# Replanning the instruction order of a four-layer streaming encoder: other durations in the planner, nine two-chunk x buffers, a held output projection, reordered first loads

**Trace summary.** The page is one execution under the profiler, slowest core; times in us unless marked ns, Lnnn a source line. Parts: engine busy times, 40 slices in busy tenths (PEclk is TensorE's granted clock), DMA queues, the critical chain, the costliest instruction groups (busy, mean ns, idle before and its releaser), DMA issues.

```text
span 3300.7 us, 64709 instructions; the slowest of 8 cores (3290.5 to 3300.7 us)
## 1 busy us (share of the span) xinstructions
PE 3136.8 (95%) x25368; PEld 2359.5 (71%) x25368; DVE 1321.6 (40%) x2366; ACT 1240.2 (38%) x1818; POOL 461.0 (14%) x860
## 2 busy tenths in 40 slices
PE   5699999999999999997997999999999999999999
PEld 3477776777777677775775768777776777768767
DVE  3543525345351534524334254352524435253321
ACT  5434425243441434333343143432524344253410
POOL 0111111111111111111110111111111111111111
PEclk9799999999999999998998999999999999999999
DMA  5896878868687786868767877687777868778685
GB/s 121 127 154 101 138 118 127 129 103 139 98 138 120 119 132 99 138 109 162 122 118 136 128 118 130 97 137 114 124 129 111 136 98 136 118 123 133 115 140 102
DMA packets 152984, 407.55 MB, mean 123 GB/s; under 512 B 29424, under 2 KB 42864, under 8 KB 152688
## 3 DMA queue, kind: packets, MB, share of 16 engines
q0 software_dynamic: 127360, 378.59, 72.8%
q1 hardware_dynamic: 25328, 24.82, 2.7%
HBM read 768.73 MB, written 14.20 MB: 237 GB/s over the span
## 4 chain that ended last, share of the span: by engine, by line
PE 84%; DVE 5%; DMA 4%; ACT 3%; issue 3%; DVEq 0%; SPq 0%; ACTq 0%
PE ps L459 79%; PE ps L461 5%; DVE xa L477 2%; DMA yT<-x 2%; DMA x<-xT 1%; ACT sq L528 1%; DVE sqs L473 1%; ACT rs L468 1%; ACT pT L468 1%; DMA gtab_sb<-gtab 0%; DVE mx L477 0%; DMA o_mk<-mk_f 0%; ACT den L468 0%; DVE den L473 0%; DVE x L473 0%
## 5 line engine op out<-in xcount | busy, mean ns | idle before, releaser
L459 PE MATMUL ps<-mx,w 128*128 128x288 bf16 x13312 | 1666.4, 288 | 19.6 <-DVE mx L477 9.9
L459 PEld LDWEIGHTS ps<-mx,w 128*128 128x128 bf16 x13312 | 1308.8, 98 | 362.3 <-issue 25.5
L468 ACT ACTIVATE rs<-ps 128x576 f32<-128x576 f32 x544 | 352.9, 651 | 1191.2 <-PE ps L459 1187.9
L459 PE MATMUL ps<-act,w 128*128 128x288 bf16 x5632 | 731.9, 286 | 0.0
L473 DVE TENSOR_TENSOR act<-ps,rs 128x576 bf16<-128x576 f32 x352 | 266.7, 758 | 1053.4 <-PE ps L459 1046.1
L459 PEld LDWEIGHTS ps<-act,w 128*128 128x128 bf16 x5632 | 534.8, 98 | 194.0 <-issue 63.4
L109 POOL DMA_DIRECT2D w<-WA x536 | 284.6, 532 | 1771.0 <-PE ps L459 1769.8
L459 PE MATMUL ps<-xa,w 128*128 128x288 bf16 x3328 | 462.7, 290 | 42.4 <-DVE xa L477 41.9
L459 PEld LDWEIGHTS ps<-xa,w 128*128 128x128 bf16 x3328 | 328.7, 99 | 149.1 <-issue 64.7
L528 ACT ACTIVATE sq<-x 128x1152 f32<-128x1152 f32 x128 | 146.5, 1161 | 500.6 <-DVE x L473 433.7
L473 DVE TENSOR_TENSOR x<-ps,x 128x288 f32<-128x288 f32 (+1 forms) x384 | 211.4, 555 | 255.2 <-PE ps L459 248.9
(11 more groups left out here) (99 smaller groups left out, 1326.4 us busy)
## 6 DMA issues: line engine op xcount, KB each, us to landing
w<-WA POOLq DMA_DIRECT2D x536, 512.0 KB, 7.6
w<-WD POOLq DMA_DIRECT2D x256, 352.0 KB, 4.7
x<-xT SPq DMA_DIRECT2D x32, 288.0 KB, 12.1
yT<-x SPq DMA_DIRECT2D x32, 288.0 KB, 8.1
mkcTs<-mkcT POOLq DMA_DIRECT2D x16, 128.0 KB, 3.6
mvcs<-mvc POOLq DMA_DIRECT2D x16, 128.0 KB, 4.5
memT_sb<-memT SPq DMA_DIRECT2D x1, 1024.0 KB, 27.0
o_mk<-mk_f SPq DMA_DIRECT2D x8, 128.0 KB, 8.9
```

The lines of the kernel that those rows point to most:

```text
L459: fn = lambda e: e.matmul(real(out), real(lhsT), real(rhs), start=first, stop=last)
L468: fn = lambda e: e.activation(out=real(out), in_=real(in_), func=func, scale=scale, bias=bias)
```

**Starting point.**

- time, median of 3 (us): 3303.1 (3301.35 to 3628.34)
- the profiled execution's own time / its span (us): 3302.3 / 3300.7
- spans of the 8 cores (us): 3290.5 to 3300.7
- mean granted TensorE clock of the cores: 0.979 to 0.981
- TensorE busy: 3136.8 us, 95% (25,368 matmuls)
- VectorE / ScalarE busy: 40% / 38%
- chain of waits: TensorE / VectorE / DMA / ScalarE / issue: 84 / 5 / 4 / 3 / 3%
- 128x128 times 128x288 matmul from mx, mean: 288 ns

**Reference program.**

```python
def layer(x, mem_k, mem_v, cache_k, cache_v, conv_state, ...):
    u = rms_norm(x, attn_norm_g) @ w_in                  # 1024 -> 1792
    q, k, v, cb, cc, cx, mq = jnp.split(u, SPLIT_IDX, axis=-1)
    q, k = rms_norm(q, q_norm_g), rms_norm(k, k_norm_g)  # per head of 64
    a = window_attention(q, k, v, sinks)                 # own 64-chunk and the two before it
    cy = cb * causal_conv(cc * cx, conv_state, conv_w)
    mo = memory_attention(rms_norm(mq, mq_norm_g), mem_k, mem_v)
    mix = concat([rms_norm(a), rms_norm(cy), rms_norm(mo)])
    h = x + mix @ w_out                                  # 1024 -> 1024
    gate, up = jnp.split(rms_norm(h, ffn_norm_g) @ w_gate_up, 2, axis=-1)
    return h + (silu(gate) * up) @ w_down                # 1024 -> 2816 -> 1024
# once per layer, for the prompt:
mk, mv = jnp.split(rms_norm(mem, mem_norm_g) @ w_mem_kv, 2, axis=-1)   # 256 tokens
mk = rms_norm(mk, mk_norm_g)
```

**Change tried.** Four parts. The planner's costs of ScalarE and VectorE operations and of hand-overs between engines get other values (a fixed drain per engine becomes a latency per pair of engines), and operations that empty PSUM get a lead of 200. x is no longer two buffers of eight chunks but nine of two chunks, taken from a pool; the loads of groups 2 and 3 are a stream of their own that runs beside the last-layer down projection. The output projection of a step depends on chunk 7 of the x that the down projection of the step before writes. At the start, gtab and x of group 0 are loaded first with two weight tiles, the other weight tiles of the first heads wait for x, the cache loads come later, and the memory keys and values become one stream for the norm and one for each layer, with lower priority numbers (earlier) than the heads. One sqh and one stg buffer go.

```diff
-    DRAIN = {"pe": 190.0, "act": 60.0, "dve": 60.0, "pool": 100.0, "sp": 0.0}
+    LAT = {("pe", "act"): 310.0, ("pe", "dve"): 300.0, ("act", "pe"): 145.0, ("dve", "pe"): 145.0, ("act", "dve"): 100.0,
+           ("dve", "act"): 95.0, ("act", "act"): 90.0, ("dve", "dve"): 130.0, ("pe", "pe"): 0.0}
...
     def ready(self, eng, reads, writes):
-        t = 0.0
+        t, lat = 0.0, self.LAT
         for k in reads:
             k = solid(k)
-            a, e = self.wt.get(k, (0.0, None))
-            if a > t and not (e == eng == "pe"):
-                t = a
+            if k in self.wt:
+                a, e = self.wt[k]
...
-                vis = t + self.DRAIN[eng]
+                vis = t
...
-                                could.append(((t + LEAN * st.prio, pi), op, st, t))
+                                could.append(((t + LEAN * st.prio - op.lead, pi), op, st, t))
...
-            self.pr[v.pool, v.idx] = max(self.pr[v.pool, v.idx], vis)
+            self.pr[v.pool, v.idx] = max(self.pr[v.pool, v.idx], vis + 150.0)
             v.refs -= 1
             if not v.refs:
                 self.free[v.pool].append(v.idx)
-                stream.held[v.pool] -= 1
+                v.own.held[v.pool] -= 1
...
-        W = Weave(S, {"U": 4, "sq": 2, "sqs": 3, "sqh": 2, "rs": 4, "pT": 4, "den": 2, "stg": 3, "ptl": 2, "w": NW})
+        W = Weave(S, {"U": 4, "sq": 2, "sqs": 3, "sqh": 1, "rs": 4, "pT": 4, "den": 2, "stg": 2, "ptl": 2, "w": NW, "x": NX})
...
-        x = [sb("x%d" % i, [128, 8, T], F32) for i in range(2)]
+        xp = [sb("x%d" % i, [128, 2, T], F32) for i in range(NX)]
...
+        xv = [[V("x") for _ in range(4)] for _ in range(NG)]
+        for v in [v for vs in xv for v in vs]:
+            v.refs = 1
+
+        def xc(g, c, n=1):
+
+            v = xv[g][c // 2]
+            return lambda: xp[v.idx][:, c % 2, :] if n == 1 else xp[v.idx][:]
+
+        def xk(g, *cs):
+            return [("x", xv[g][c // 2], c % 2, si) for c in cs for si in range(2)]
+
 
 
         def mm(out, lhsT, rhs, first, last, reads, wkey, n, inc, tp=None, cost=None):
...
+            base = 170 if "ps" in [k[0] for k in reads] else 207
             tab = {AF.Ln: "exp", AF.Exp: "exp", AF.Silu: "silu"}.get(func)
-            return Op("act", [(fn, reads, writes, True, 130 + 0.833 * n, None)], tab=tab)
+            return Op("act", [(fn, reads, writes, True, base + 0.833 * n, None)], tab=tab)
...
-                               100 + 1.045 * n, None)])
+                               155 + 1.045 * n, None)])
...
+        def soon(op, ns=EVAC):
+
+            op.lead = ns
+            return op
...
                     w = src.shape[-1]
-                    yield o_dma("pool", lambda v=v, w=w: wb[v.idx][:, 0:w], src, ("ld_w%d", v), w * 512, reads=self.reads,
+                    yield o_dma("pool", lambda v=v, w=w: wb[v.idx][:, 0:w], src, ("ld_w%d", v), w * 512, reads=self.reads if i > 1 else (),
                                 writes=[("w", v)], before=["wq"])
...
-        def s_heads(g, l):
-
-            yield from cache_loads(g, l)
-            tiles = Tiles([WA[l, t] for t in (0, 1, 2, 6)])
+        def s_heads(g, l, late=()):
+
+            tiles = Tiles([WA[l, t] for t in (0, 1, 2, 6)], late)
...
             yield from block_pair(tiles, to_uq(4), [("uq", 4)])
+            yield from cache_loads(g, l)
             for c in range(4, 6):
...
-        def s_out(g, l):
-
-            xb = g % 2
+        def s_out(g, l, hold):
+
             tiles = Tiles([WA[l, 9 + t] for t in range(4)])
             for c in range(8):
                 if c % 2 == 0:
                     wv, wkey, loads = tiles.next(8)
                     yield from loads
                 u = V("U")
-                yield from gemm_unit(u, wv, wkey, 128 * (c % 2), mx, "mx")
-                o = halves(x[xb][:, c, :])
-                yield o_tt(o, u2(u, H), o, ALU.add, T, [bk(u, 0), bk(u, 1), ("x", xb, c, 0), ("x", xb, c, 1)],
-                           [("x", xb, c, 0), ("x", xb, c, 1)])
-            yield from xnorm(xb, l, 8, mx, "mx")
+                yield from gemm_unit(u, wv, wkey, 128 * (c % 2), mx, "mx", hold)
+                o = lambda c=c: halves(xc(g, c)())
+                yield soon(o_tt(o, u2(u, H), o, ALU.add, T, [bk(u, 0), bk(u, 1)] + xk(g, c), xk(g, c)))
+            yield from xnorm(g, l, 8, mx, "mx")
 
         def s_up(g, l):
...
                 if l == L - 1:
-                    yield o_dma("sp", yT[g, 128 * c:128 * c + 128, :], x[xb][:, c, :], "st_y%d" % c, 294912,
-                                reads=[("x", xb, c, 0), ("x", xb, c, 1)])
-                    if c > 0 and g + 2 < NG:
-                        yield load_x(g + 2, c - 1)
-            if l == L - 1 and g + 2 < NG:
-                yield load_x(g + 2, 7)
-
-        def load_x(g, c, reads=()):
-            return o_dma("sp", x[g % 2][:, c, :], xT_in[g, 128 * c:128 * c + 128, :], "ld_x%d%d" % (g % 2, c), 294912, reads=reads,
-                         writes=[("x", g % 2, c, 0), ("x", g % 2, c, 1)])
+                    yield o_dma("sp", yT[g, 128 * c:128 * c + 128, :], xc(g, c), "st_y%d" % c, 294912, reads=xk(g, c))
+
+        def s_x(g):
+            for c in range(8):
+                yield o_dma("sp", xc(g, c), xT_in[g, 128 * c:128 * c + 128, :], ("ld_x%%d_%d" % (c % 2), xv[g][c // 2]), 294912,
+                            writes=xk(g, c))
 
         def cache_loads(g, l):
             for k, ap, src, n in (("kcT", kcT[:], kcT_in[l, g], 65536), ("vc", vc[:], vc_in[l, g], 65536),
...
-        def s_mem():
+        def s_memn():
 
             m = "memreg"
-            landed = [("x", 0, c, 0) for c in range(8)]
-            yield o_dma("sp", memT[:], memT_in.rearrange("(c p) t -> p c t", p=128), "ld_mem", 1048576, reads=landed, writes=["memT"])
-            for c in range(8):
-                yield load_x(1, c, reads=landed)
-            tiles = Tiles([WA[l, t] for l in range(L) for t in (7, 8)], reads=landed)
             u = V("U")
...
+        def s_mem(l):
+
+            m = "memreg"
+            tiles = Tiles([WA[l, t] for t in (7, 8)])
...
-        def first_x():
-            for c in range(8):
-                yield load_x(0, c)
+        def first_loads():
             yield o_dma("sp", gtab[:], gtab_in, "ld_gtab", 94208, writes=["gtab"])
+            yield from s_x(0)
+            yield o_dma("sp", memT[:], memT_in.rearrange("(c p) t -> p c t", p=128), "ld_mem", 1048576, writes=["memT"])
             yield o_dma("sp", cv[:], cv_in, "ld_cv", 32768, writes=["cv"])
-            for l in range(L):
-                yield o_act(esink[:, 4 * l:4 * l + 4], gcol(l, 42, 4), AF.Exp, 4, ["gtab"], ["esink"])
+            yield from s_x(1)
 
         def copies():
             for l in range(L):
@@ -981,20 +996,31 @@
                     yield o_dma("sp", o_ks[l, s, :, 0:64], kcT_in[l, s, :, 64:128], "st_d2d", 32768)
                     yield o_dma("sp", o_vs[l, s, 0:64, :], vc_in[l, s, 64:128, :], "st_d2d", 32768)
 
-        first = Stream(first_x(), 4, 0)
+        def sinks():
+            for l in range(L):
+                yield o_act(esink[:, 4 * l:4 * l + 4], gcol(l, 42, 4), AF.Exp, 4, ["gtab"], ["esink"])
+
+        def front(s, late=()):
+            g, l = seq[s]
+            return [Stream(s_norm(g, l), 12, 1.5), Stream(s_heads(g, l, late), 16, 3, U=2), Stream(s_conv(g, l), 12, 4, U=2)]
+
+        first = Stream(first_loads(), 4, 0)
         W.run([first], [first], "exp")
-
-        def front(s):
-            g, l = seq[s]
-            return [Stream(s_norm(g, l), 12, 1.5), Stream(s_heads(g, l), 16, 3, U=2), Stream(s_conv(g, l), 12, 4, U=2)]
-
-        lead = front(0) + [Stream(s_mem(), 10, 4, U=1)]
+        lead = front(0, xk(0, 7)) + [Stream(s_memn(), 10, 1.8)]
+        lead += [Stream(s_mem(l), 16, 1.9 + 0.2 * l, U=2 if l == 0 else 1) for l in range(L)] + [Stream(sinks(), 4, 3)]
         for s, (g, l) in enumerate(seq):
-            at, ow, up = Stream(s_attn(g, l), 40, 1), Stream(s_out(g, l), 16, 2.5, U=2), Stream(s_up(g, l), 12, 6, U=1)
+            hold = xk(seq[s - 1][0], 7) if s else ()
+            at, ow, up = Stream(s_attn(g, l), 40, 1), Stream(s_out(g, l, hold), 16, 2.5, U=2), Stream(s_up(g, l), 12, 6, U=1)
             nxt = front(s + 1) if s + 1 < n else []
-            W.run(lead + [at, ow] + nxt + [up], lead + [at, ow] + nxt[:2], "exp")
+            more = []
+            if s > 0 and seq[s - 1][1] == L - 1 and seq[s - 1][0] + 2 < NG:
+                more = [Stream(s_x(seq[s - 1][0] + 2), 8, 2)]
+            W.run(lead + more + [at, ow] + nxt + [up], lead + more + [at, ow] + nxt[:2], "exp")
             up.quota, up.prio = {}, 1
             dn = Stream(s_down(g, l), 10, 6, U=1)
+            if l == L - 1:
+                for v in xv[g]:
+                    v.refs -= 1
             cp = [Stream(copies(), 4, 9)] if s == 0 else []
             late = nxt[2:]
```

More of the change, by code:

```diff
@@ L24 @@
 NW = 10
+NX = 9
 LEAN = 100.0
+EVAC = 200.0
 class Ev:
@@ L129 @@
 class V:
```

(111 more changed lines are left out.)

5 lines of the change are left out of this document (3 added, 2 removed).

**Predicted.** The prediction took TensorE to bound the kernel wherever it is fed, with gains only in stretches behind that pace. Its terms, 8 + 27 + 30 + 10 - 2 = 73 us, gave 3230 us, range 3195 to 3272.

**After the run.** Change in run time: -3.3%.

The kernel takes 3193.4 us (median of 4 executions, 3192.2 to 3197.3) where the one before takes 3302.4 us (3301.4 to 3303.1): a ratio of 0.9672, interval 0.9653 to 0.9691, or 109 us less. Some executions, of whatever kernel, show the cores of one die or both at a lower granted clock and take longer; the times given from here on are medians of the others. The forecast was 3230 us with 3195 to 3272 as the range. In the profiled execution the slowest core spans 3190.6 us against 3300.7, TensorE is busy 97% instead of 95%, with the same 25,368 matmuls.

The account below looks back on a forecast made before the run.

Parts of the forecast that it names:

- the term for ordinary steps: Ordinary steps, 3.75 us idle per 200 us: little to find, truer costs give perhaps 10 us over the run.
- The start: First 160 us, 46 and 36 us lost: x and gtab first give 8 us, earlier memory keys and values 27.
- The first 8 us: At the start, loading x and gtab first moves the first gemm from 36.6 us to near 28: 8 us off.
- The strongest rival that the prediction named: Memory chain, bound by stores and single buffers, still delays the first up projection; half the gains come: 3260 us.
- the memory's 27 us: At the start, memory keys and values as a stream per layer overlap the projections: 27 of 45 us back.
- the middle's 30: At the change of groups, the ninth buffer and the held output projection take back 30 of 48 us.
- The change of groups: 24 us lost twice while the last x chunk waits for store and load; 30 of 48 us come back.
- The hold: At the change of groups, the held output projection, 128 matmuls or 16 us, covers behind the down projection.
- cost of 2 us at the end: At the very end the last down projection but one can no longer cover the last norm: 2 us lost.

**Why the prediction was wrong.**

The direction was right, the size was not: 73 us were forecast and 109 came, and 3193.4 us lies just under the range, which began at 3195.

**The main cause** of the measured time is the planner, not what it plans: with its durations, latencies and the lead of evictions put back alone, the kernel took 3263.4 us, so some 70 of the 109 us hang on them. They act in every ordinary step. There TensorE went from 8048 to 8334 matmuls per 1000 us, which is 69 us over the 2000 us of ordinary steps looked at, because two kinds of stumbles vanished. One is the head projection that followed VectorE's normalization chunk by chunk while two finished output-projection results waited for eviction: the lead removed it, and with the lead alone taken out the time was 3241.1 us and the waits were back. The other is matmuls planned before their operands are through, the first attention product behind its exponential and some sums of squares: the new durations removed them, and with the old durations beside the lead it was 3226.9 and 3230.2 us and those matmuls waited.

**The step that failed** is the term for ordinary steps: "In ordinary steps there is little to find in 3.75 us per 200; truer costs give perhaps 10 us over the run." It read the loss off the idle time, and off a matmul rate that already held the stumbles: the 8.1 per us that the prediction took as the full pace are 1620 matmuls in 200 us, where the kernel after does 1664. By the pace of the kernel after, the two ordinary stretches lost 34 and 35 us per 1000, about 6.9 in 200 and not 3.75, and all of it came back: 69 us in 2000, where the term gave 10 for the whole run. Afterwards 0.26 us were idle in 1000.

That the loss was larger than the idle time could be seen before. In the head projection that follows the normalization chunk by chunk, five matmuls start 0.73 us apart; in an unbroken row, such as the 32 output-projection matmuls from 549.16 to 553.08 us, one starts every 0.12 us. So a series costs 5 x (0.73 - 0.12) = 3 us and not the 2.25 of its waits, and five series make 15 us in 1000. The second half of the error was to take back only a small part: the waits were one repeated pattern of few causes, and it went whole.

**The start**, forecast at 8 + 27 = 35 us (8 for x and gtab loaded first, 27 for the memory keys and values as earlier streams), gave 18 on the slowest core and 14 on the average of the eight. The first 8 us did not come: in the first 80 us the kernel after does 260 matmuls, the one before 279. x did land early, and xa was ready from 26 us on instead of 31. But the kernel before began its head projections at 31.45 us, chunk by chunk behind xa, and ran at full pace from 36.55 us on; the 36.6 us that the prediction took for the first gemm is the start of the latter. In the kernel after they begin at 36.45 us, with eight matmuls and then a new wait, held by what was planned ahead of them in TensorE's list. TensorE of the kernel after:

```profile
35.11 0.59 PE L477 MATMUL ps<-msq,ones 128*128 128x256 bf16 x2 [6.01 <-ACT msq L486]
35.49 1.17 PE L477 MATMUL ps<-sqs,ones 128*128 128x288 bf16 x4
36.45 2.13 PE L477 MATMUL ps<-xa,w 128*128 128x288 bf16 x8
43.89 0.64 PE L477 MATMUL ps<-sqs,ones 128*128 128x288 bf16 x2 [5.31 <-DVE sqs L492]
44.32 2.12 PE L477 MATMUL ps<-xa,w 128*128 128x288 bf16 x8
```

The sums of squares of the memory and of the second group's x, whose loads land late, stand ahead of head projections that could run. That the planner believed those loads to be faster than they are would explain it; its modelled times were not read out, so this is not shown. The gain came later, from 80 us (443 matmuls instead of 356 up to 160 us) to 320 us, as expected of the memory streams, though that was not tested alone. The strongest rival that the prediction named, that only half of the memory's 27 us and of the middle's 30 would come, is about what happened at the start, and was outweighed by the ordinary steps.

**The change of groups**, forecast at 30 us, gave 16 on the slowest core and 21 on the average, and its ordinary steps account for nearly all of that: at 34 us per 1000 they had lost some 18 us in this stretch (an estimate from the ordinary stretches), and now lose nothing. Of the holes themselves next to nothing was taken back. With the planner's part put back, the new buffers and loads had cut the loss of the whole stretch from 57 to 66 us to 38 to 48 over the cores, with ordinary steps as slow as before; the new planner fills the ordinary steps, but its holes are longer. It is the lead that lengthens them: with the lead alone taken out the stretch lost 23 to 34 us, stumbling ordinary steps included, and with it 35 to 48 without any. The chain of waits there still has the last store and the last load behind each other (start us, duration us):

```profile
1458.75 16.07 DMA yT<-x
...
1474.88 17.26 DMA x<-xT
```

They take 16.1 and 17.3 us where the kernel before had 13.7 and 12.8, with the DMA engines at a share of 1.03 from 1460 to 1480 us. This is so at both changes and on all cores: 31 to 34 us for the pair after, 25 to 27 before, and 21 to 25 in the kernel after without the lead. The step of the prediction is that a ninth buffer "puts this chain two chunks earlier": it did, the last load now waits for the store of chunk 5 and not of chunk 7, but the chain became longer. How much of the hole is this chain, and how much is that TensorE had used up its filler work earlier, was not tried.

**The hold**, the dependence of the output projection on the down projection before it, was called cover of 16 us at the change of groups and is worth nothing: 3193.1 us without it, with the same instruction lists, and alone in the kernel before a ratio of 1.0005. Its cost of 2 us at the end is nothing as well. That the output projection runs behind the down projection is real; it does so without the dependence.

**What to carry to other kernels.**

Idle time is not all that an engine loses: a share of 98% busy hid as much slow time as idle time. Count instructions against the pace that they have in an unbroken row, like against like: an unbroken row of 128x288 matmuls runs at 8.2 per us, while the mix with attention's smaller matmuls reaches 8.3. When a planner or a hand-made order decides, its errors repeat in every step, so a wait of 0.45 us that stands five times in every step is worth following to its cause: here, PSUM evictions queued behind a long run of independent work on the same engine. Evictions go first, and an operation is placed by measured durations of what it waits for, with the hand-over included. What helps in every step can hurt in a rare one: the lead that gained 48 us in all lengthened the changes of groups. A dependence that is added to force an order should be tried against none: the planner may put it there already.

**What the runs showed of the hardware.**

Short waits can cost twice. In the kernel without the lead five waits of 0.45 us, none of them longer, with 1.77 us busy in 4, were followed by 4 us at a mean granted clock of 0.57, most of it at the lower level of 1.2 GHz, in which 22 matmuls were done instead of 33: 4.2 us lost in this step against 2.25 us of waits. It does not happen every time: 10 of the 12 such series in the ordinary stretches of that kernel were followed by the lower level, 5 of 10 in the kernel before (the one at 554 us was not), while the kernel after has no such series and a clock of 1.00 in all its ordinary windows. The Trainium skill, page "TensorE: Matmul & The Clock Gate", section "A second HAM failure mode: psum-queue depth-cycling", tells of a kernel in which frequent short idles of TensorE between groups of matmuls make its clock go back and forth; by that, the trace agrees, with waits of 0.45 us and a clock of 0.57 behind them.

The transfers at a change of groups did not get shorter with the better order: a store and the load behind it, one chunk of 288 KB each, took 33.3 us after and 26.5 us before. Without the lead, with the same loads and buffers, such a pair took 22.7 us (10.4 and 12.3), so the order planned for the compute engines reaches into the time of a transfer; through what was not traced.
